# Transfers at the start: the first slab and x alone, constants and parameters behind them

**Profiler page.** How to read it: one execution, slowest core, us unless ns; L and a number is a source line. 1 busy time by engine, 2 the same in 40 slices (tenths; PEclk the granted TensorE clock), 3 DMA queues, 4 the chain that set the end, 5 groups by cost and what they waited for, 6 DMA issues and landing times.

```text
span 1804.9 us, 25755 instructions
## 1 busy us (share of the span) xinstructions
PE 1763.6 (98%) x9640; PEld 1432.4 (79%) x9640; DVE 945.6 (52%) x1520; ACT 646.2 (36%) x1130; POOL 134.4 (7%) x272
## 2 busy tenths in 40 slices
PE   6999999999999999999999999999999999999998
PEld 6778777788878888888877787777888888888886
DVE  4787667545444444422248866775543544444223
ACT  4322556532233222221253235665222522322113
POOL 3701000000000000000036010000000000000000
PEclk9989999999999999999999999999999999999999
DMA  7344211122522232222253441211224223223222
GB/s 267 100 103 114 71 54 53 47 94 95 163 82 93 93 99 99 94 94 93 93 223 98 111 113 54 59 48 58 95 95 149 72 94 100 98 93 102 96 93 84
DMA packets 67322, 177.47 MB, mean 98 GB/s; under 512 B 14672, under 2 KB 26960, under 8 KB 66464
## 3 DMA queue, kind: packets, MB, share of 16 engines
q1 hardware_dynamic: 40192, 140.53, 23.9%
q0 software_dynamic: 4832, 21.54, 3.7%
q10 hardware_dynamic: 22208, 14.16, 3.3%
HBM read 164.37 MB, written 9.18 MB: 96 GB/s over the span
## 4 chain that ended last, share of the span: by engine, by line
PE 91%; DVE 4%; DMA 2%; DVEq 2%; ACT 1%; issue 1%; ACTq 0%
PE ps L500 19%; PE ps L502 19%; PE ps L501 19%; PE ps L540 6%; PE ps L539 6%; PE ps L538 6%; PE ps L799 2%; PE ps L786 2%; PE ps L772 2%; DVE ta L1301 1%; PE ps L705 1%; PE ps L700 1%; PE ps L669 1%; PE ps L529 1%; PE ps L775 1%; DMA xt<-xin 1%
## 5 line engine op out<-in xcount | busy, mean ns | idle before, releaser
L500 PE MATMUL ps<-xh,whi 128*128 128x512 f32 x1312 | 519.6, 396 | 6.5 <-ACT upool L1107 3.6
L502 PE MATMUL ps<-xh,wlo 128*128 128x512 f32 x1312 | 511.7, 390 | 0.0
L501 PE MATMUL ps<-xl,whi 128*128 128x512 f32 x1312 | 511.2, 390 | 0.0
L1295 DVE TENSOR_TENSOR wlo<-raw,whi 128x1024 fp32r<-128x1024 f32 x264 | 323.7, 1226 | 329.4 <-ACT whi L916 319.0
L916 ACT ACTIVATE whi<-raw 128x1024 fp32r<-128x1024 f32 x264 | 278.7, 1056 | 348.7 <-PE ps L540 234.3
L500 PEld LDWEIGHTS ps<-xh,whi 128*128 128x128 f32 x1312 | 246.7, 188 | 59.4 <-issue 8.9
L502 PEld LDWEIGHTS ps<-xh,wlo 128*128 128x128 f32 x1312 | 246.5, 188 | 52.7
L501 PEld LDWEIGHTS ps<-xl,whi 128*128 128x128 f32 x1312 | 246.9, 188 | 48.6
L538 PE MATMUL ps<-whi,hh 128*128 128x512 f32 x352 | 137.5, 391 | 0.0
L540 PE MATMUL ps<-whi,hl 128*128 128x512 f32 x352 | 137.0, 389 | 0.0
L539 PE MATMUL ps<-wlo,hh 128*128 128x512 f32 x352 | 137.0, 389 | 0.0
(11 more groups left out here) (333 smaller groups left out, 2388.8 us busy)
## 6 DMA issues: line engine op xcount, KB each, us to landing
raw<-wstream SPq DMA_DIRECT2D x264, 512.0 KB, 3.6
w<-w1s POOLq DMA_DIRECT2D x4, 2048.0 KB, 11.6
sm<-smalls POOLq DMA_DIRECT2D x2, 1084.0 KB, 6.1
xt<-xin ACTq DMA_DIRECT2D x4, 512.0 KB, 10.8
scratch_u<-pa ACTq DMA_DIRECT2D x8, 256.0 KB
toep<-scratch_k ACTq DMA_DIRECT2D x4, 512.0 KB
scratch_y<-y ACTq DMA_DIRECT2D x8, 256.0 KB
yfm<-scratch_y POOLq DMA_DIRECT2D x8, 256.0 KB, 6.1
```

The costliest lines, as they stand in the source:

```text
L500: pe.matmul(ps[:, bank, :], wh, hi[:, k, :], start=first and i == 0, stop=False)
L501: pe.matmul(ps[:, bank, :], wh, lo[:, k, :], start=False, stop=False)
L502: m = pe.matmul(ps[:, bank, :], wl, hi[:, k, :], start=False, stop=last and i == len(blocks) - 1)
L1295: dve.tensor_tensor(wlo[:, c % 2, :], raw[:, c % 2, :], whi[:, c % 2, :].bitcast(f32), SUB).then_inc(lo_ready, 1)
```

**Old kernel.**

| what | value |
|---|---|
| time, median of 3 runs | 1805.02 us (1800.95 to 1807.87) |
| the profiled execution's own time | 1806.7 us |
| its span | 1804.9 us |
| TensorE busy | 1763.6 us, 98% |
| VectorE busy | 945.6 us, 52% |
| ScalarE busy | 646.2 us, 36% |
| GpSimd busy | 134.4 us, 7% |
| mean granted TensorE clock | 0.993 |
| one slab's high part (ScalarE), low part (VectorE) | 1056 ns, 1226 ns |
| DMA in the stretch 0 to 8.3 us, 8.3 to 16.5 us | 269 GB/s, 343 GB/s |

**Task.**

```python
for l in range(2):
    proj = x @ w_in[l]                         # (512, 1024) x (1024, 5400)
    (u_ssm, u_pool, q, k_c, v_c, k_s, v_s, k_w, v_w, nsa_g, br_g) = jnp.split(proj, IN_OFFSETS, axis=-1)
    y_ssm = s5_mixer(u_ssm, ...)               # lam_bar = exp(lam * exp(log_dt)); diagonal complex scan
    y_pool = pool_mixer(u_pool, ...)
    y_nsa = nsa_mixer(q, k_c, v_c, ..., positions, ...)  # rope(q), rope(keys): cos, sin of positions * inv
    merged = sum of sigmoid(br_g) * (branch @ w_branch[l])
    x = layer_norm(ALPHA * x + merged @ w_out[l], ...)
    h_gate, h_up = jnp.split(x @ ffn_w_in[l], 2, axis=-1)
    x = layer_norm(ALPHA * x + (silu(h_gate) * h_up) @ ffn_w_out[l], ...)
```

**Modification.** The sync queue asks for slab 0, waits until two quarters of x are rounded, and then asks for slab 1; the loop over the other slabs is as before. The scan's rates and steps (the first 48 columns of `smalls`) are a transfer of their own, asked for first on GpSimd's queue; constants, positions, norms, the rest of `smalls` and the zeros for `scr_k` are asked for when the last quarter of x is in. The compression weights (`w1s`) are asked for after two slabs instead of at once. In the first layer the powers of the rates come ahead of the first copies out of PSUM on ScalarE, and the work on the rope tables is cut in three pieces on VectorE, between the splits of slabs 2 to 5, with its two sines behind the split of slab 5 on ScalarE. In the second layer only the transfer of `smalls` is cut in two, and `w1s` waits for two slabs.

```diff
@@ -259,7 +259,7 @@
         act_out_freed, dve_out_freed = sem("act_out_freed"), sem("dve_out_freed")
         x_in = [sem("x_in_%d" % g) for g in range(4)]
         x_hi, x_ready = sem("x_hi"), sem("x_ready")
-        consts_in, small_in = sem("consts_in"), sem("small_in")
+        consts_in, small_head_in, small_in = sem("consts_in"), sem("small_head_in"), sem("small_in")
         w1_in = [sem("w1_keys_in"), sem("w1_values_in")]
         rope_arg, rope_done = sem("rope_arg"), sem("rope_done")
         toep_zero = sem("toep_zero")
@@ -372,11 +372,14 @@
 
         @block.sync
         def _(sp):
-            with sp.Fori(0, L * NSLAB // 2) as h:
+            sp.dma_start(raw[:, 0, :], wstream[0, :, :]).then_inc(raw_loaded[0], 16)
+            sp.wait_ge(x_hi, 2)
+            sp.dma_start(raw[:, 1, :], wstream[1, :, :]).then_inc(raw_loaded[1], 16)
+            with sp.Fori(0, L * NSLAB // 2 - 1) as h:
                 for s in range(2):
 
-                    sp.wait_ge(lo_ready, h * 2 + (s + 1))
-                    sp.dma_start(raw[:, s, :], wstream[ds(h * 2 + s, 1), :, :].rearrange("a p n -> p (a n)"))\
+                    sp.wait_ge(lo_ready, h * 2 + (s + 3))
+                    sp.dma_start(raw[:, s, :], wstream[ds(h * 2 + (s + 2), 1), :, :].rearrange("a p n -> p (a n)"))\
                         .then_inc(raw_loaded[s], 16)
 
             for half in range(2):
@@ -398,13 +401,26 @@
                 pool.wait_ge(signal, value)
                 pool.tensor_tensor(carry[:, 0:1], carry[:, 1:2], carry[:, 1:2], ADD)
 
-            pool.dma_start(cn[:, :], consts).then_inc(consts_in, 16)
-            pool.dma_start(nrm[:, :, :], norms).then_inc(consts_in, 16)
-            pool.dma_start(kro[:, 0, :].bitcast(i32), pos.partition_broadcast(P)).then_inc(consts_in, 16)
+            head = 3 * GP
+
+            def load_head(l):
+
+                pool.dma_start(sm[:, 0:head], smalls[l, :, 0:head]).then_inc(small_head_in, 16)
+
+            def load_small(l):
+
+                pool.dma_start(sm[:, head:NSM], smalls[l, :, head:NSM]).then_inc(small_in, 16)
+
+            load_head(0)
             pool.memset(toep[:, :, :], 0.0).then_inc(toep_zero, 1)
             pool.memset(carry[:, :], 0.0).then_inc(toep_zero, 1)
             pool.wait_ge(toep_zero, 2)
 
+            wait(x_in[3], 16)
+            pool.dma_start(cn[:, :], consts).then_inc(consts_in, 16)
+            pool.dma_start(kro[:, 0, :].bitcast(i32), pos.partition_broadcast(P)).then_inc(consts_in, 16)
+            pool.dma_start(nrm[:, :, :], norms).then_inc(consts_in, 16)
+            load_small(0)
             for j in range(4):
                 pool.dma_start(scr_k[j, :, :, 0:P], toep[0:SC, :, :]).then_inc(k_zeroed, 16)
 
@@ -424,10 +440,12 @@
                 return tt(oi, t1, t2, ADD)
 
             for l in range(L):
-                wait(mix_ready, l * 4 + 1)
-                pool.dma_start(sm[:, :], smalls[ds(l, 1), :, :].rearrange("a p n -> p (a n)")).then_inc(small_in, 16)
-
-                wait(slab_done, l * NSLAB + 2)
+                if l:
+                    wait(mix_ready, l * 4 + 1)
+                    load_head(l)
+                    load_small(l)
+
+                wait(slab_done, l * NSLAB + 4)
                 for j in range(2):
                     pool.dma_start(w1[:, j, :], w1s[ds(l * 2 + j, 1), :, :].rearrange("a p n -> p (a n)")).then_inc(w1_in[j], 16)
 
@@ -978,9 +996,6 @@
                 if q == 0:
                     split_hi(0, 0)
             split_hi(0, 1)
-            act.wait_ge(rope_arg, 1)
-            act.activation(sin_t[:, :], sin_t[:, :], ACT.Sin)
-            act.activation(cos_t[:, :], cos_t[:, :], ACT.Sin).then_inc(rope_done, 1)
             for l in range(L):
                 hl_ = l * (NSLAB // 2)
                 ao = l * ACT_OUTS
@@ -992,22 +1007,32 @@
                     slab_out(hl_ + i // 2, i % 2)
                     act.activation(pa[:, i, :], ps[:, i % 2 if i > 1 else 4 + i, :], ACT.Copy).then_inc(act_out_freed, 1)
 
-                act.wait_ge(small_in, l * 16 + 16)
+                def first_powers():
+
+                    act.wait_ge(angle_ready, l + 1)
+                    for t in range(9):
+                        act.activation(rp[:, t, :], st[:, 1, :], ACT.Exp, scale=float(t))
+                    act.activation(php[:, 1, 1, :], st[:, 2, :], ACT.Sin)
+                    act.activation(php[:, 0, 1, :], st[:, 3, :], ACT.Sin).then_inc(sincos_ready, 1)
+
+                act.wait_ge(small_head_in, l * 16 + 16)
                 act.activation(st[:, 0, :], smv("ldt"), ACT.Exp).then_inc(dt_ready, 1)
+                if l == 0:
+                    first_powers()
                 a1_out(0)
                 a1_split(1)
                 a1_out(1)
                 a1_split(2)
-
-                act.wait_ge(angle_ready, l + 1)
-                for t in range(9):
-                    act.activation(rp[:, t, :], st[:, 1, :], ACT.Exp, scale=float(t))
-                act.activation(php[:, 1, 1, :], st[:, 2, :], ACT.Sin)
-                act.activation(php[:, 0, 1, :], st[:, 3, :], ACT.Sin).then_inc(sincos_ready, 1)
+                if l:
+                    first_powers()
                 for i in range(2, NA1):
                     a1_out(i)
                     if i < NA1 - 1:
                         a1_split(i + 1)
+                    if l == 0 and i == 4:
+                        act.wait_ge(rope_arg, 1)
+                        act.activation(sin_t[:, :], sin_t[:, :], ACT.Sin)
+                        act.activation(cos_t[:, :], cos_t[:, :], ACT.Sin).then_inc(rope_done, 1)
 
                 def load_z2(n, j):
                     act.wait_ge(z_perm, l * 2 + (n + 1))
@@ -1326,15 +1351,21 @@
                 tt(orr, t[0], t[1], ADD if conj else SUB)
                 return tt(oi, t[2], t[3], SUB if conj else ADD)
 
-            def to_phase(x, co, k):
+            def turns(x, k):
 
                 dve.tensor_scalar(k, x, 1.0 / (2 * math.pi), MAGIC, MUL, ADD)
                 dve.drain()
                 dve.tensor_scalar(k, k, MAGIC, None, SUB)
                 dve.drain()
+
+            def remainder(x, k):
+
                 for part in (TWO_PI_1, TWO_PI_2, TWO_PI_3):
                     dve.scalar_tensor_tensor(x, k, -part, x, MUL, ADD)
                     dve.drain()
+
+            def cosine_phase(x, co):
+
                 dve.tensor_scalar(x, x, PI_F, -PI_F, MIN, MAX)
                 dve.drain()
                 dve.scalar_tensor_tensor(co, x, -1.0, x, MUL, MAX)
@@ -1440,10 +1471,11 @@
                 dve.drain()
                 dve.tensor_scalar(sin_t[:, :], kro[:, 1, :], cnv("inv"), None, MUL)
                 dve.drain()
+                turns(sin_t[:, :], kro[:, 1, :])
 
             def signed_phases():
 
-                to_phase(sin_t[:, :], cos_t[:, :], kro[:, 1, :])
+                cosine_phase(sin_t[:, :], cos_t[:, :])
                 dve.tensor_scalar(sin_t[:, :], sin_t[:, :], cnv("sgn"), None, MUL).then_inc(rope_arg, 1)
                 dve.tensor_copy(identb[:, :], cnv("ident")).then_inc(masks_ready, 1)
                 dve.tensor_copy(dmaskb[:, :], cnv("dmask")).then_inc(masks_ready, 1)
@@ -1458,10 +1490,7 @@
                 tt(xl[:, v[0], v[1]].rearrange(four, j=P), x, xh[:, v[0], v[1]].rearrange(four, j=P).bitcast(f32), SUB).then_inc(x_ready, 2)
                 if q == 0:
                     split_lo(0, 0)
-                if q == 1:
-                    angles()
             split_lo(0, 1)
-            signed_phases()
 
             for l in range(L):
                 hl_ = l * (NSLAB // 2)
@@ -1474,11 +1503,19 @@
                 tt(st[:, 1, :], are, st[:, 0, :], MUL)
                 tt(st[:, 2, :], aim, st[:, 0, :], MUL)
                 dve.drain()
-                to_phase(st[:, 2, :], st[:, 3, :], st[:, 4, :]).then_inc(angle_ready, 1)
+                turns(st[:, 2, :], st[:, 4, :])
+                remainder(st[:, 2, :], st[:, 4, :])
+                cosine_phase(st[:, 2, :], st[:, 3, :]).then_inc(angle_ready, 1)
                 a1_lo(1)
+                if l == 0:
+                    angles()
                 a1_lo(2)
+                if l == 0:
+                    remainder(sin_t[:, :], kro[:, 1, :])
                 dve.memset(hst[:, :, :, 0:1], 0.0)
                 a1_lo(3)
+                if l == 0:
+                    signed_phases()
                 a1_lo(4)
                 dve.wait_ge(lam_ready, l + 1)
                 dve.tensor_scalar(st[:, 5, :], lam[:, 0, 1, :], 1.0, None, SUB)
@@ -1556,6 +1593,8 @@
                     dve.drain()
                     dve.wait_ge(ka_copied, b + 1)
                     tt(kam[:, :, 0:SC], kam[:, :, 0:SC], skip[:, 8 * j:8 * j + 8, :], ADD).then_inc(ka_ready, 1)
+
+                dve.wait_ge(small_in, (l + 1) * 16)
 
                 def add_positions(j):
                     dve.wait_ge(z2_in[j], (l + 1) * 64)
```

**Estimate beforehand.** TensorE, busy 98% of the span, was taken as the bound, so only its idle time could be bought. Stops 2.3 + 1.2, first product 0.3 and clock 2.2 us made 6.0, scan powers perhaps 1 more: 1798 us, range 1792.5 to 1802.5.

**Effect.** Change in run time: +0.42%.

The changed kernel takes 1811.7 us (median of 6 runs, 1810.8 to 1814.72) against 1804.76 us before (6 runs): ratio 1.0042, 95% interval 1.0028 to 1.0056. It is slower by 7 us. The profiled execution took 1811.3 us (1806.7 us before).

What follows compares the result with a forecast made beforehand.

Steps and rivals of the forecast that it cites:

- 3.5 us of stops: First 31 us: TensorE's 2.3 us stop for x's second quarter goes; the second slab's 2.6 us stop shrinks to about 1.4.
- 0.3 us of an earlier first product: Start of the kernel: TensorE's first product, before which it waits 8.3 us, comes perhaps 0.3 us earlier.
- 2.2 us of a clock that rises sooner: Start: an unbroken first half slab brings products 0.12 instead of 0.21 us apart one half slab sooner, saving 2.2 us.
- 1 us from earlier scan powers: Scan powers start earlier on ScalarE and GpSimd, for perhaps another 1 us.
- Nothing later is removed, and TensorE passes the start's gain on to the end.: After the start: no later time is saved, and the start's 6.0 us reach the kernel's end.
- The start's sum of 6.0 us: First 31 us: stops 2.3 + 1.2 us, first product 0.3 us and clock 2.2 us, together 6.0 us.
- The strongest way to a slower time: Parameters and 4 MB weights meet the stream; three splits 3 us late each, about 1808 us; slower by over 0.5%: 0.04.

**Why the prediction was wrong.**

**What was forecast.** A gain of 7 us, 1798 us: at the start 3.5 us of stops, 0.3 us of an earlier first product and 2.2 us of a clock that rises sooner, together 6.0 us, and 1 us from earlier scan powers. Measured were 1811.7 us against 1804.8 us, a loss of 7 us.

**The main cause.** The change also moved the ask for the compression weights (`w1s`, 4 MB on GpSimd's queue) in the second layer from the layer's start to behind two slabs, and this alone costs more than all the rest of the change gained (4.6 us). With that one wait put back the changed kernel took 1799.9 us, 11.8 us less. With that one wait moved in the kernel before and nothing else, it took 1816.1 us, 11.6 us more. Both ways it is the same price.

**How it costs that.** In the kernel a drain stands behind the ask on GpSimd, and GpSimd did not pass it until the 4 MB had landed: its next instruction came 15.2 us (before) and 16.7 us (after) after the ask began, though the ask's rows last 1.09 us. Behind it come four stores of x and then the powers of the scan's rates. With the ask 12.0 us later (916.60 against 904.58 us) the powers came about 11 us later (VectorE reads them at 949.66 us, before at 939.04 us), and VectorE, which takes its work in order, stood 17.4 us at that wait with the split of the seventh slab behind it. TensorE, busy without a stop there before, stood 9.8 us for that slab, a stop that the profile puts down to "issue" and to no engine. Its granted clock was then 0.50, the lower of its two levels, from 953.7 to 957 us. The chain of the kernel after shows it (start us, us, what):

```profile
943.95 9.83 issue
953.78 0.77 PE ps L518
954.54 0.43 PE ps L519
954.97 0.43 PE ps L520
...
957.89 0.23 PE ps L518
958.12 0.24 PE ps L519
```

Products come 0.43 us apart behind the stop, and 0.23 us apart from 957.89 us on.

**Hold, not collision.** The rival was that 4 MB at that moment run into the stream of slabs. With the same bytes asked for at the same moment on ScalarE's queue, GpSimd began the powers at 921.2 instead of 942.2 us and the stop was gone, while two slabs did come late (3.9 us at most) and TensorE waited 1.2 us for their low parts. So the stop was the hold, and the collision is real but small there. That kernel took 1804.2 us, 4.2 us more than with the ask early on GpSimd; TensorE's rows put all of this after 988 us, at a stop of 2.4 us for another transfer and a granted clock of 0.50 behind it, and whether the collision led to that was not tried.

The Trainium skill, "DMA: Bandwidth & Descriptors", section "Issuing engines are not separate DMA queues", says that issuing from several engines saves only the sequencer's time to start a transfer, "which is usually small relative to the DMA itself". The trace agrees as far as the ask itself goes: its rows last 1.09 us on GpSimd and 1.15 us on ScalarE, while the two transfers landed 13.1 us (median) after they were asked for on GpSimd. The hold is not in the ask but in the drain behind it, of which the sentence says nothing. With the first layer's ask put behind the powers, a copy that follows the ask without a drain ran 1.1 us after the ask began (37.13 against 35.99 us), and the instruction behind the next drain only at 51.69 us. On ScalarE's queue the same bytes held nothing: ScalarE's next instruction began at 917.49 us, 1.25 us after the ask.

**The step that failed.** "Nothing later is removed, and TensorE passes the start's gain on to the end." The diff's list of what changes in the second layer was read, and the later ask in it was taken to be free, since the weights are not wanted until 966 us. What it delayed was not the weights but everything that stands behind the ask on GpSimd. The rows to read were GpSimd's around 904 us, where the hold of 14.13 us already stood, and VectorE's wait for the powers of 3.2 us, which said that this chain had little room. The 1 us from earlier scan powers failed by the same hold in the first layer: their inputs were ready 14 us sooner on ScalarE (its last sine began at 20.40 us, before at 34.13 us), but GpSimd, held behind its ask, began on them at 40.96 us, before at 35.42 us.

**What was right.** The start's sum of 6.0 us: TensorE began on slab 2 at 24.66 us, before at 30.96 us, 6.3 us earlier. The terms did not all come as forecast, and that the sum fits is in part luck. Stops gave more: one of 2.3 us went, the other shrank to 0.28 us (1.4 us were forecast to stay), and a third, 0.8 us ahead of slab 2, which the sum did not have, went too. The first product came 1.7 us later and not 0.3 us earlier, since the first quarter of x was in later (conversion at 6.39 us, before at 4.72 us); why was not tried. The faster pace of products came one half slab sooner (0.12 us apart from 15.97 us on, in place of 24.15 us), as the 2.2 us of the forecast wanted it. That this is the clock is not shown: the granted clock in the profile is 1.00 over the whole first 30 us in both kernels, also where products are 0.21 us apart.

**What of the start reached the end.** The change without the late ask took 1799.9 us beside 1804.5 us, 4.6 us less, not 7. In the first layer the same ask, moved from 20.24 to 24.94 us, also made the powers later (48.3 against 43.7 us), and at slab 12 the lead of 6.3 us was down to 1.1 us (low parts at 111.16 and 112.24 us). Asking behind the powers there moved the hold and gained nothing (1803.0 us). The lead of the profile after must not be read as the start's gain from there on: the profiled execution before ran at a granted clock of 0.52 between 110 and 120 us, and the kernel before with only the second layer's ask changed, so with the same first layer, ran at 1.00 there. At slab 19 that second execution was 5.4 us ahead of the first, and the changed kernel 5.8 us, so against an execution without this drop it was 0.4 us ahead. The fastest executions lie as close (1798.4 us without the late ask, 1798.9 us before). So it may be that little of the start's gain outlived the first layer and that much of the 4.6 us is how often an execution meets such a drop; one profile of each kernel cannot show it.

The strongest way to a slower time was told as a collision of parameters and weights with the stream, and late splits in the first layer, 1808 us. The outcome lay on that side, but by another way and in the other layer.

**What to carry to other kernels.**

When a transfer is moved, look at the engine that asks for it, not only at when its data are wanted: whatever stands behind the ask on that engine moves too, and where a drain stands behind a large ask on GpSimd, the rows behind the drain show how long the engine is held (15 us for 4 MB here). In a loop over layers check every pass by itself, since a change meant for the first pass moves the later ones as well. An engine that works in order, with its wait for a side chain ahead of the work that TensorE needs, turns a late side chain into a stop; its wait before the change (3.2 us here) says how much room there is.

**What the runs showed of the hardware.**

A drain on GpSimd behind its own transfers lasted until they had landed. After, the second ask for the weights began at 917.2 us, the longest landing took 15.9 us, which makes 933.1 us, and GpSimd went on at 933.30 us. Before it was 905.1 + 14.4 = 919.5 us, and it went on at 919.80 us. The four stores of x behind it show the same (935.4 + 6.5 = 941.9 us, and on at 942.17 us). An instruction that stands between the ask and the drain is not held: the copy at 37.13 us ran 1.1 us after its ask began, and the drain behind it lasted until 51.69 us (36.6 + 14.9 = 51.5 us). The landings, from the view of the tile in the kernel after, for the weights and for the stores:

```profile
L450 POOL DMA_DIRECT2D w<-w1s x2: 530/547/564, 916.6 to 917.2; - x2
...
DMA to landing us min/median/max: 10.2/13.1/15.9
```

```profile
L455 POOL DMA_DIRECT2D scratch_x<-xt x4: 533/542/562, 933.8 to 935.4; - x4
...
DMA to landing us min/median/max: 4.4/5.4/6.5
```

The profile puts this time down to "issue", so it looks like an engine with nothing to do. A stop of 9.8 us was followed by about 4 us of products 0.43 us apart instead of 0.23 us, at a granted clock of 0.50, so it cost TensorE more than its own length. And two executions with the same first layer (the kernel before, and the same with the second layer's ask late) had 0.52 and 1.00 as granted clock between 110 and 120 us, behind stops of 1.9 and 0.9 us for the same transfer, and were 5.4 us apart by slab 19. A difference of some microseconds between two single profiles can be the clock's, and only repeated runs of one-line changes, 11.8 and 11.6 us here, carried the verdict.
